# The SSD decay rows broadcast in one pass over 48 rows, and the FFN2 value columns on 256 tokens

## What was changed

The cumulated decays are kept as a rounded fp32r part on rows 0 to 15 and their rest on rows 32 to 47, with zeros between, and one fp32r matmul with ones over 48 rows replaces the fp32 matmul over 16. VectorE builds the two parts and a 48-row selector in six operations ahead of the first diagonal product. The diagonal operand gets a place of its own and is no longer shared with the squares of the norm. In FFN2 the two value groups of a chunk are multiplied with 256 tokens instead of 258 and evicted so.

```diff
--- before.py
+++ after.py
@@ -239,11 +239,13 @@
     first = ExitStack()
     M.update(shared([
         ("proj", [45, T1], F32), ("upto", [P], F32), ("causal", [384], F32),
-        ("conv_out", [4, T1], F32), ("step", [7, T1], F32), ("step_rows", [5, 16], F32),
+        ("step", [7, T1], F32), ("step_rows", [5, 16], F32),
         ("cb", [4, P], F32), ("b_rows", [2, P], F32), ("state0", [2, 512], F32),
-        ("diag", [2, 512], F32), ("y_r", [2, T1], F32), ("head_sq", [2, T1], F32),
+        ("y_r", [2, T1], F32), ("head_sq", [2, T1], F32),
         ("head_r", [4, T1], F32), ("soft", [2, 8], F32),
     ], first))
+    M.update(shared([("conv_out", [4, T1], F32), ("diag", [2, 512], F32R)]))
+    M.update(shared([("rows_r", [4 * T1], F32R), ("y_sq", [4, T1], F32)], first))
     for names in (
         [("xdt", [2, 1024], F32), ("xdte", [1024], F32), ("seg", [2, 512], F32),
          ("gmat", [2, 512], F32), ("cte", [2, 512], F32)],
@@ -279,7 +281,8 @@
     proj = M["proj"]
     psum = nc.alloc_psum_tensor("psum", [P, 8, 512], F32)
 
-    y_sq = M["diag"][:].rearrange("p a (b t) -> p (a b) t", t=T1)
+    y_sq = M["y_sq"][:]
+    ones_r, cum_r = M["rows_r"][0:48, 0:P], M["rows_r"][0:48, P:P + T1]
 
     Z = M["z"]
     Z_A, Z_R, Z_B, Z_K, Z_V = range(5)
@@ -1406,9 +1409,9 @@
                 hb, c = divmod(n, 2)
                 if n >= 2:
                     dve.wait_ge(S["sg_row"], n - 1)
-                dg = M["diag"][0:16, n % 2].rearrange("p (h l) -> p h l", l=CH)
-                dve.tensor_tensor(dg, over(s_[5][:, c * CH:c * CH + CH], 1, 4),
-                                  over(ident[0:16, 4 * hb:4 * hb + 4], 2, CH), ALU.mult) \
+                dg = M["diag"][0:48, n % 2].rearrange("p (h l) -> p h l", l=CH)
+                dve.tensor_tensor(dg, over(cum_r[:, c * CH:c * CH + CH].bitcast(F32), 1, 4),
+                                  over(step[0:48, 2, 4 * hb:4 * hb + 4], 2, CH), ALU.mult) \
                     .then_inc(S["sg_diag"], 1)
 
             def segments(n):
@@ -1508,6 +1511,14 @@
                                           over(srows[:, 4, hs], 2, 64), ALU.mult) \
                             .then_inc(S["xdt_made"], 1)
                 yield from until(STEP[0] - 2)
+                link(dve.memset(step[0:48, 1:3], 0.0))
+                link(dve.tensor_copy(cum_r, step[0:48, 1]))
+                link(dve.tensor_copy(cum_r[0:16], s_[5]))
+                link(dve.tensor_tensor(cum_r[32:48], s_[5], cum_r[0:16].bitcast(F32),
+                                       ALU.subtract))
+                link(dve.tensor_tensor(step[0:48, 2, 0:16], ident[0:48, 0:16], ident[0:48, 32:48],
+                                       ALU.add))
+                link(dve.tensor_copy(ones_r, ones[0:48]))
                 sums_diag(0)
                 yield from until(41)
                 for g in range(2):
@@ -1685,6 +1696,10 @@
                         .then_inc(S["ff_fflo"], 1)
 
                 def leave_up(v, j):
+                    if by_rows and j >= 2:
+                        leave(v + 4 * j + 4, (pair0 + j) % 2, up[:, 2 * j:2 * j + 2, lead:T], T1,
+                              t0=lead)
+                        return
                     leave(v + 4 * j + 4, (pair0 + j) % 2, up[:, 2 * j:2 * j + 2, 0:T], T)
 
                 def leave_down(v, d):
@@ -1727,7 +1742,7 @@
                     for j in range(3):
                         leave(u + 10 + j, (pair0, 1 - pair0, 2)[j], up[:, 2 * j:2 * j + 2, 0:T], T)
                     lo_group(u + 16)
-                    leave(u + 16, 3, up[:, 6:8, 0:T], T)
+                    leave(u + 16, 3, up[:, 6:8, lead:T], T1, t0=lead)
                 else:
                     lo_group(u + 4)
                     rstd_of(norm, T, D, EPS)
@@ -2493,7 +2508,7 @@
                     pe.wait_ge(S["sg_seg"], 2 * n - 1)
                     if n % 2 == 0:
                         pe.wait_ge(S["sg_e1"], n // 2)
-                pe.matmul(psum[:, 4], ones[0:16, :], M["diag"][0:16, n % 2],
+                pe.matmul(psum[:, 4], ones_r, M["diag"][0:48, n % 2],
                           start=True, stop=True).then_inc(S["sg_row"], 1)
 
             def head_products(n):
@@ -2664,7 +2679,10 @@
 
                 def ups(v, g):
                     for j in range(4):
-                        group(v + 4 * j, g + j, (pair0 + j) % 2, tc, T)
+                        if by_rows and j >= 2:
+                            group(v + 4 * j, g + j, (pair0 + j) % 2, slice(T0, T2), T1)
+                        else:
+                            group(v + 4 * j, g + j, (pair0 + j) % 2, tc, T)
 
                 def downs(v, g, i, hi_, lo_):
                     pe.wait_ge(S["ff_fflo"], i + (n0 + 1))
@@ -2699,8 +2717,8 @@
                              act_lo[:, :, tc], 4 * k, T, k == 0, k == 3)
                     pe.wait_ge(*norm_at(norm, "ms", 1))
                     for k in range(4):
-                        unit(u + 12 + k, k, 3, act_hi[:, :, tc], act_lo[:, :, tc], 4 * k, T, k == 0,
-                             k == 3)
+                        unit(u + 12 + k, k, 3, act_hi[:, :, T0:T2], act_lo[:, :, T0:T2], 4 * k, T1,
+                             k == 0, k == 3)
                 else:
                     group(u, g0, pair0, tc, T, lambda j: norm_at(norm, "lo", 4 * j + 4))
                     group_with_sum(norm, u + 4, g0 + 1, (pair0 + 1) % 2, tc, T)
```

## What the kernel has to compute

```python
# block 1, SSD: per head, chunks of L = 128 tokens
a_cum = jnp.cumsum(log_a, axis=-1)
seg = a_cum[..., :, None] - a_cum[..., None, :]
decay = jnp.where(tril, jnp.exp(jnp.where(tril, seg, 0.0)), 0.0)
y_diag = jnp.einsum('bgrcls,bcsgrp->bclgrp', cb[:, :, None] * decay, xdt)

# block 2, FFN2 (D_FF = 5632)
def conv_glu(x, w_gate_up, conv_ffn, w_down):
    gu = x @ w_gate_up
    gate, up = jnp.split(gu, 2, axis=-1)
    gate = causal_dwconv_2(gate, conv_ffn)
    return (jax.nn.silu(gate) * up) @ w_down
```

## Baseline

| | |
|---|---|
| median of 3 runs | 2562.14 us (2561.93 to 2566.41) |
| the profiled execution's own time | 2559.77 us |
| its span in the trace | 2557.7 us |
| TensorE matmul busy | 2493.8 us (98%) |
| TensorE weight load busy | 2384.4 us (93%) |
| VectorE busy | 1662.6 us (65%) |
| ScalarE busy | 1209.3 us (47%) |
| mean granted TensorE clock | 0.995 |
| chain of waits that ended last | TensorE 91%, VectorE 5%, ScalarE 2%, issue 1% |

### Its profile

How to read it: one execution, slowest core, us unless ns; L and a number is a source line. 1 busy time by engine, 2 the same in 40 slices (tenths; PEclk the granted TensorE clock), 3 DMA queues, 4 the chain that set the end, 5 groups by cost and what they waited for, 6 DMA issues and landing times.

```text
span 2557.7 us, 60840 instructions
## 1 busy us (share of the span) xinstructions
PE 2493.8 (98%) x25641; PEld 2384.4 (93%) x25641; DVE 1662.6 (65%) x2142; ACT 1209.3 (47%) x1446; POOL 82.9 (3%) x79
## 2 busy tenths in 40 slices
PE   8999999999999999999999999998999999999997
PEld 7988999999999999999898889898999999999996
DVE  6766667666666666668755646566766656666666
ACT  5646545545454544446533343245544444444444
POOL 2000001000000000004000000001000000000000
PEclk9999999999999999999999999999999999999999
DMA  7544545655555565555533333345555555555553
GB/s 213 168 141 141 157 160 174 197 186 183 185 182 183 178 196 179 183 172 167 152 110 102 109 93 108 106 138 164 185 186 180 189 186 183 183 186 182 187 182 122
DMA packets 397817, 420.54 MB, mean 164 GB/s; under 512 B 15406, under 2 KB 372498, under 8 KB 397522
## 3 DMA queue, kind: packets, MB, share of 16 engines
q1 hardware_dynamic: 397170, 416.46, 52.5%
q10 hardware_dynamic: 496, 1.84, 0.2%
HBM read 416.14 MB, written 2.10 MB: 164 GB/s over the span
## 4 chain that ended last, share of the span: by engine, by line
PE 91%; DVE 5%; ACT 2%; issue 1%; SPq 0%; DMA 0%; ACTq 0%; DVEq 0%
PE psum L2357 26%; PE psum L2358 24%; PE psum L2359 24%; PE psum L2371 3%; PE psum L2372 3%; PE psum L2373 3%; PE psum L2796 2%; DVE w_lo L1264 2%; ACT w_hi L691 1%; PE psum L2969 1%; DVE act_lo L1302 0%; PE psum L2926 0%; PE psum L3000 0%; PE psum L2904 0%; PE psum L2585 0%
## 5 line engine op out<-in xcount | busy, mean ns | idle before, releaser
L2357 PE MATMUL psum<-act_hi,w_hi 128*128 128x256 f32 (+3 forms) x4752 | 1364.3, 287 | 24.8 <-DVE act_lo L1302 13.2
L2358 PE MATMUL psum<-act_lo,w_hi 128*128 128x256 f32 (+3 forms) x4752 | 1338.7, 282 | 0.0
L2359 PE MATMUL psum<-act_hi,w_lo 128*128 128x256 f32 (+3 forms) x4752 | 1335.2, 281 | 0.0
L691 ACT ACTIVATE w_hi<-raw 128x1024 fp32r<-128x1024 f32 x788 | 830.5, 1058 | 1042.5 <-PE psum L2359 918.5
L1264 DVE TENSOR_TENSOR w_lo<-raw,w_hi 128x1024 fp32r<-128x1024 f32 x788 | 969.3, 1239 | 521.6 <-ACT w_hi L691 521.0
L2357 PEld LDWEIGHTS psum<-act_hi,w_hi 128*128 128x128 f32 x4752 | 893.9, 188 | 41.6 <-DVE act_lo L1302 15.1
L2358 PEld LDWEIGHTS psum<-act_lo,w_hi 128*128 128x128 f32 x4752 | 895.1, 188 | 3.6 <-issue 2.2
L2359 PEld LDWEIGHTS psum<-act_hi,w_lo 128*128 128x128 f32 x4752 | 895.4, 188 | 0.0
L2357 PE MATMUL psum<-ff_hi,w_hi 128*128 128x256 f32 x640 | 181.7, 284 | 6.3 <-DVE resid L1285 3.3
L2358 PE MATMUL psum<-ff_lo,w_hi 128*128 128x256 f32 x640 | 180.6, 282 | 0.0
L2359 PE MATMUL psum<-ff_hi,w_lo 128*128 128x256 f32 x640 | 180.5, 282 | 0.0
(11 more groups left out here) (394 smaller groups left out, 1881.6 us busy)
## 6 DMA issues: line engine op xcount, KB each, us to landing
raw<-in_w_in SPq DMA_DIRECT2D x188, 512.0 KB, 3.8
raw<-in_w_up SPq DMA_DIRECT2D x176, 512.0 KB, 3.6
raw<-in_w_down SPq DMA_DIRECT2D x176, 512.0 KB, 3.6
raw<-in_w_gate_up SPq DMA_DIRECT2D x176, 512.0 KB, 3.5
raw<-in_w_out SPq DMA_DIRECT2D x64, 512.0 KB, 3.5
x_rows<-in_x SPq DMA_DIRECT2D x8, 256.0 KB, 5.8
out_x<-out_rows SPq DMA_DIRECT2D x8, 256.0 KB, 2.2
raw<-in_w_in SPq DMA_DIRECT2D x4, 384.0 KB, 3.4
```

The source lines that it names most:

```text
L691: act.activation(w_hi[:, slot], raw[:, slot], ACT.Copy).then_inc(S["hi_done"], 1)
L2357: pe.matmul(out_, wh, xh, start=first and r == 0, stop=False)
L2358: pe.matmul(out_, wh, xl, start=False, stop=False)
L2359: mm = pe.matmul(out_, wl, xh, start=False, stop=last and r == RK - 1)
```

## A guess before measuring

TensorE was taken to bound the kernel where the change acts. Savings of 6.7 us in the broadcasts and 4.5 us in FFN2, less 0.5 us of wait, gave 10.7 us less: 2551.5 us, range 2546 to 2558.

## On the chip

The edit hardly moved the run time (-0.35%).

| | before | changed |
|---|---|---|
| median, us | 2562.69 (7 runs, 2559.82 to 2566.41) | 2554.37 (7 runs, 2552.12 to 2556.89) |
| profiled execution, us | 2559.77 | 2556.89 |
| its span, us | 2557.7 | 2555.2 |

The ratio is 0.9965, with a 95% interval of 0.9954 to 0.9976: 6.1 to 11.8 us less.

A forecast was written before the change was run, and what follows sets the result against it.

The forecast's parts named there:

- What TensorE no longer has to do should come off the end nearly whole.: Decay-broadcast stretch and FFN2: TensorE, busy 97.95 of 101 us and without a gap, passes its savings on almost fully.
- The single-pass broadcast at 0.3 us, saving 0.84 us each, 6.7 us in all.: Eight decay broadcasts: each falls from about 1.14 us to 0.3 us, some switching cost included; 8 x 0.84 = 6.7 us saved.
- the forecast's 21.9 us for 96 of them: FFN2 down matmuls of 512 columns: 32 x 3 start within 21.9 us, 0.23 us each, the broadcast's price basis.
- contracting over 48 rows costs nothing more: Decay broadcasts: contracting over 48 rows costs TensorE nothing more.
- FFN2 at 4.5 us, between 1.9 us by columns and 6 us by the comparison with FFN1: FFN2 value groups, 256 columns instead of 258: 4.5 us counted as saved, between two estimates of 1.9 and 6 us.
- The forecast counted 2112 matmuls: FFN2: 2112 matmuls become 256 wide, half of each chunk's 384 over 11 chunks.
- The comparison of a chunk of FFN1 with one of FFN2: Same 384 matmuls: 44.9 us in FFN1, 46.0 in FFN2; half narrowed saves 0.55 us a chunk, 6 us over 11.
- The price by columns: FFN2: at 0.23 us for 512 columns, two fewer columns save only 2112 x 2 x 0.45 ns = 1.9 us.
- The six preparing operations at 0.5 us of waiting: VectorE before the first broadcast: six small operations, once, perhaps 2 us, counted as 0.5 us of added wait.
- The way to a slower kernel: VectorE's chain of six stalls TensorE, and faster broadcasts only wait for segments and head norms: 2568 us; chance of slower 0.03.

## Afterwards

### Why the prediction was right, and where its terms were off

The forecast was 2551.5 us in a range of 2546 to 2558; 2554.37 us was measured, 8.3 us less by medians where 10.7 were forecast. The main cause of the measured outcome is that TensorE bounds the kernel in both places and has less to do: 5.1 us less in FFN2 and 3.1 us less around the broadcasts. With the FFN2 columns changed alone the kernel took 2557.19 us against 2562.66 us, ratio 0.9978 (0.9968 to 0.9988). With the broadcasts changed alone it took 2558.82 us, and by the starts of its matmuls the stretch with the eight broadcasts was 3.07 us shorter.

**"What TensorE no longer has to do should come off the end nearly whole."** This held in FFN2, where TensorE has no gap, and failed in the broadcasts. Three of the eight stand in front of a product with head squares (the squares from which the head norms are made) that ScalarE delivers late. There TensorE waited 0.69 us before and 1.32 us after, and the stretch from the last matmul of one weight unit to the first of the next stayed at 3.17 us: the broadcast's saving became a wait. When ScalarE's roots of the head norms were moved one slot earlier, the three waits went and the three stretches fell to 1.79, 1.79 and 1.78 us. TensorE was busy for 97.95 of the 101 us around the broadcasts, which hid this; the trace before had these waits by name, 2.1 us in three. A wait already there in a place that is made shorter marks the savings that will not arrive.

**The single-pass broadcast at 0.3 us, saving 0.84 us each, 6.7 us in all.** The step that failed is the size of this term: 3.1 us arrived. Of the 3.6 us that are missing, 2.5 us (3 x 0.84) are the three savings that became waits, and 1.1 us (5 x 0.22) the price of the new matmul. Instead of 1.26 us between the starts of the matmuls around the first broadcast there are 0.64 us, so 0.62 us is saved, in five of eight. The price was taken from 512-column matmuls in a stream where every matmul has 128 rows (0.23 us; the forecast's 21.9 us for 96 of them is 21.7 us in its rows, from the first to the last of one kind, which gives the same). The new one has 48. It starts 0.21 us after the one ahead, in place of 0.12 us, and the next starts 0.43 us after it. With the contraction widened to 128 rows, zeros added, these were 0.12 and 0.22 us and the stretch was 0.34 us. So 0.30 us are the price of one 48-row matmul between 128-row ones: its weight load and the one behind it start only together with their own matmuls, and with 128 rows each starts while the matmul ahead still runs. The forecast's sentence that contracting over 48 rows costs nothing more missed this: more rows would have been cheaper. "TensorEngine Tiling (Array Packing)" of the Trainium skill, section "Key Properties", says that changing the tiling mode, not just the tile, drains TensorE. The 0.64 us against 0.34 us fit that if a 48-row matmul counts as another mode than a 128-row one, which no run here shows.

**FFN2 at 4.5 us, between 1.9 us by columns and 6 us by the comparison with FFN1.** It is 5.1 us from the first to the last matmul of FFN2: the step from one matmul to the next fell from 119.5 to 117.0 ns. The forecast counted 2112 matmuls, and 2016 have changed, since one of the two value groups of the first chunk keeps 258 tokens. The comparison of a chunk of FFN1 with one of FFN2 was nearly right (1.1 us a chunk; 384 x 2.5 ns are 1.0 us), because FFN1's matmuls take just the window that the change takes, 256 columns from column 16. The price by columns (0.9 ns for two) was far too small. Why is only half settled. It is not the width alone: 256 columns that begin at column 14 take 120.2 ns, and the kernel with them 2561.27 us, 6.9 us above the changed one. Nor is it the begin alone: 258 columns from column 0 take 120.9 ns. What a window of columns costs here depends on where it begins as well as on how wide it is. An explanation by the reads of memory that a window touches would fit but was only argued; 256 columns from column 0 were not tried in this place.

**The six preparing operations at 0.5 us of waiting.** They took 2.06 us of VectorE and nothing of TensorE: from its state products to the first broadcast TensorE needed 7.43 us before and 7.43 us after. The way to a slower kernel had two parts. The first, that TensorE would stand for this chain, did not come about; that VectorE makes the rests of the weights three units ahead fits this, but was not tested. The second, that the faster broadcasts would only wait for the head norms, came true for three of the eight.

The sum of what arrived, 3.1 + 5.1 - 0 = 8.2 us, agrees with the 8.3 us between the medians. The term that was too large (3.6 us in the broadcasts) and those that erred the other way (0.6 us in FFN2, 0.5 us in the preparation) partly made up for each other; to that extent the total came out close by luck.

### What to carry to other kernels

Before a matmul in front of a wait is made cheaper, see who ends the wait: if it is another engine's chain, the saving goes into the wait until that chain is moved. Here moving it one slot earlier was worth 4.1 us beside the cheaper broadcasts: 1.9 us of that was the broadcasts' own saving, and most of the rest the 2.1 us of waits that were there before. A matmul of few rows amid a stream of 128-row ones is worth trying on 128 rows with zeros (0.30 us less in one place here, 0.19 us in four). And the columns of a moving window have no constant price: compare the steps of both windows in a trace, since dropping the first two columns of 258 gave 2.5 ns a matmul, and the same width two columns to the left cost 0.7 ns more than the 258.

### What the runs showed of the hardware that was not expected

- The step of back-to-back matmuls of 128 rows and new weights at full granted clock: 117.0 ns for 256 columns from column 16, 120.2 ns for 256 from column 14, 119.5 ns for 258 from 14, 120.9 ns for 258 from 0, 233.3 ns for 512 in the down matmuls. Elsewhere in the kernel before, 260 columns from column 12 took 120.3 ns and 272 from column 0 took 125.3 ns.
- A 48-row matmul cost 0.30 us more than one of 128 rows in the one place where all around it had 128x128 blocks. The load of its weights and the load behind it did not run ahead under the matmul before them, as they did with 128 rows.
- The profiled execution of the changed kernel had a lower granted clock for a few microseconds after the last broadcast, where the kernel before and the broadcasts alone had the full clock in the same stretch. The windows of the changed kernel, 20 us and then its first part:

```profile
221.00:241.00 20.00, 19.61 (x146) 17.70 (x147) 13.79 (x19) 10.66 (x12) 0.00 (x0) 0.91 0.46 132
221.70:229.00 7.30, 7.30 (x49) 6.78 (x48) 4.16 (x7) 2.30 (x5) 0.00 (x0) 0.79 0.50 144
```

  The mean of 0.79 says that the clock stood at the lower of its two levels (1.2 GHz) for a part of that time. From the first weight-unit matmul behind the eighth broadcast to the last one before the next head-norm product TensorE took 7.28 us there (221.75 to 229.03) and 5.90 us before (223.42 to 229.32), 1.4 us for the same work. Ahead of it the engine had waited 1.32 us for the head squares. The kernel with the broadcasts alone had the same wait and kept the full clock, so the wait by itself does not bring this on, and it is counted to neither term.
- The same happened in block 2, where TensorE stands for VectorE for 3.5 us and again for 2.35 us in both kernels. In the stretches 1240 to 1260 and 1260 to 1280 us, which hold these waits and what follows them, the mean granted clock was 1.00 and 1.00 before and 0.91 and 0.91 after, and the profiled execution of the changed kernel lost 3.1 us there. With the FFN2 columns changed alone, a kernel that up to there does the work of the kernel before, it was 0.83 and 0.91, and with the broadcasts changed alone 1.00 and 1.00: it varies from one profiled execution to the next without the change. These 3.1 us, the 1.6 us at and behind the eighth broadcast (the stretch that holds the broadcast was itself 0.24 us longer) and the 1.15 us of later start are why the spans of the two profiled executions differ by 2.5 us and not by about 8.
